# A fused decoder block on eight cores: first-free slots for the last down blocks, and eight low parts on VectorE

## What was changed

The eight tail blocks get their slots one by one: each takes the slot of 0 to 7 that comes free first (before: a fixed one). The split buffers of the first history weights, which lie over these slots, change their order to match, as do the waits on them; ScalarE makes the third history high part two down blocks later. One mixer product (`inputs(1)`) is issued one unit later. The low parts of the four plain blocks and of the first four down blocks are made by VectorE, at fixed places in its order, with a semaphore of their own.

```diff
-TAIL_SLOTS = {("down", c, q): 4 * (c - PAIRS + 2) + q for c in (PAIRS - 2, PAIRS - 1) for q in range(HALVES)}
+TAIL_BLOCKS = [("down", c, q) for c in (PAIRS - 2, PAIRS - 1) for q in range(HALVES)]
+TAIL_SLOTS = {}
...
-        elif what in TAIL_SLOTS:
-            n = TAIL_SLOTS[what]
+        elif what in TAIL_BLOCKS:
+            n = min((BLOCK_END[last[n]], n) for n in range(8) if n not in TAIL_SLOTS.values())[1]
+            TAIL_SLOTS[what] = n
...
+def tail_blocks_used(slots):
+
+    return max(BLOCK_AT[what] for what, n in TAIL_SLOTS.items() if n in slots) + 1
...
-LOW_ORDER = list(range(N_HEAD)) + PLAIN_HIGHS + [i for i in range(N_HEAD, N_BLOCKS) if i not in PLAIN_HIGHS]
-BLOCK_LOW = {i: n + 1 for n, i in enumerate(LOW_ORDER)}
+PLAIN_LOWS = PLAIN_HIGHS + [BLOCK_AT["down", 0, q] for q in range(HALVES)]
+LOW_ORDER = [i for i in range(N_BLOCKS) if i not in PLAIN_LOWS]
+BLOCK_LOW = {i: n + 1 for order in (LOW_ORDER, PLAIN_LOWS) for n, i in enumerate(order)}
...
-        raw_at += [rR + 4 * KB * n for n in range(4)] + [rSplit + 4 * KB * n for n in range(6)]
+        raw_at += [rR + 4 * KB * n for n in range(4)] + [rSplit + 4 * KB * n for n in (4, 5, 2, 3, 0, 1)]
...
-        split_at = [rR + 16 * KB] + [rSplit + 8 * KB * n for n in range(3)] + [rX + 24 * KB, rX + 16 * KB, rH + 24 * KB]
+        split_at = [rR + 16 * KB] + [rSplit + 8 * KB * n for n in (2, 1, 0)] + [rX + 24 * KB, rX + 16 * KB, rH + 24 * KB]
...
-                engine.wait_ge(S["block_used"], (LAST_UP, tail_block(PAIRS - 2, 1), tail_block(PAIRS - 2, 3), tail_block(PAIRS - 1, 1))[u] + 1)
+                engine.wait_ge(S["block_used"], tail_blocks_used((6 - 2 * u, 7 - 2 * u)) if u else LAST_UP + 1)
...
-                    pe.wait_ge(S["block_ready"], BLOCK_LOW[p21])
+                    pe.wait_ge(S["plain_block_ready"], BLOCK_LOW[p21])
...
-                pe.wait_ge(S["block_ready"], BLOCK_LOW[i])
+                pe.wait_ge(S["plain_block_ready" if i in PLAIN_LOWS else "block_ready"], BLOCK_LOW[i])
...
-                    if (kind, n, k) == ("gate_a", 1, 1):
+                    if (kind, n, k) == ("gate_a", 1, 2):
                         inputs(1)
...
-                    if what[2] < 2:
-                        high(what[2] + 1)
+                    if what[2] in (0, 2):
+                        high(1 + what[2] // 2)
...
-            for p in range(len(ADA_FIRST) * KD, ADA_HEAD - 4):
+            def plain_low(i):
+
+                n = BLOCK_SLOT[i]
+                dve.wait_ge(S["block_split"], BLOCK_HIGH[i])
+                dve.tensor_tensor(block_low[n][:, :], block_raw[n][:, :], block_high[n][:, :].bitcast(F32),
+                                  sub).then_inc(S["plain_block_ready"], 1)
+
+            first = len(ADA_FIRST) * KD
+            for p in range(first, first + 2):
+                ada_tile(p)
+            for i in PLAIN_LOWS[:2]:
+                plain_low(i)
+            for f in range(HEAD_F):
+                first_gated(f)
+            for i in PLAIN_LOWS[2:4]:
+                plain_low(i)
+            for p in range(first + 2, first + 4):
                 ada_tile(p)
             for f in range(HEAD_F):
-                first_gated(f)
-            for f in range(HEAD_F):
                 first_fg_low(f)
-            for p in range(ADA_HEAD - 4, ADA_HEAD):
+            for i in PLAIN_LOWS[4:]:
+                plain_low(i)
+            for p in range(first + 4, ADA_HEAD):
                 ada_tile(p)
```

More of the change, by code:

```diff
@@ L154, in placed_in_order @@
             out += [("down", f // 2 - 1, q) for q in range(HALVES)]
-    out += list(TAIL_SLOTS)
-    return [BLOCK_AT[what] for what in out]
+    return [BLOCK_AT[what] for what in out + TAIL_BLOCKS]
 def block_slots():
@@ L592, in block_kernel @@
               "x_scaled", "h_split", "h_ready", "h_summed", "h_sum_split", "h_sum_ready", "t1_ready",
-              "block_formed", "block_split", "block_ready", "block_used", "p1_copied", "up_summed", "silu_half0", "silu_half1",
+              "block_formed", "block_split", "block_ready", "plain_block_ready", "block_used", "p1_copied", "up_summed", "silu_half0", "silu_half1",
               "w_split", "w_low_ready", "unit_used",
```

## What the kernel has to compute

```python
def swiglu(h, w1, w3, w2):
    return (jax.nn.silu(h @ w1) * (h @ w3)) @ w2

h = modulate(rms_norm(x, g_ffn1[l]), sh1, sc1)
x = x + 0.5 * gt1[:, None, :] * swiglu(h, w1_a[l], w3_a[l], w2_a[l])   # D_FF = 2816
h = modulate(rms_norm(x, g_mix[l]), sh2, sc2)
x = x + gt2[:, None, :] * hybrid_mixer(h, w_in[l], ...)                # then a second swiglu
```

## Baseline

| what | value |
|---|---|
| timed runs, median (lowest to highest) | 1094.88 us (1063.88 to 1176.36) |
| the profiled execution's own time | 1044.13 us |
| its span, slowest core (all cores) | 1042.3 us (1038.8 to 1042.3) |
| TensorE busy | 973.4 us, 93% |
| VectorE, ScalarE, GpSimd busy | 69%, 37%, 31% |
| chain that ended last, TensorE's share | 79% |
| GpSimd low parts of blocks (L759) | 189 of 1454 ns mean |
| VectorE subtraction, 128x1024 (L1701) | 66 of 1222 ns mean |

### Profiler output for the unedited kernel

The page is one execution under the profiler, slowest core; times in us unless marked ns, Lnnn a source line. Parts: engine busy times, 40 slices in busy tenths (PEclk is TensorE's granted clock), DMA queues, the critical chain, the costliest instruction groups (busy, mean ns, idle before and its releaser), DMA issues.

```text
span 1042.3 us, 11597 instructions; the slowest of 8 cores (1038.8 to 1042.3 us)
## 1 busy us (share of the span) xinstructions
PE 973.4 (93%) x4296; PEld 748.4 (72%) x4296; DVE 717.9 (69%) x926; ACT 382.3 (37%) x605; POOL 325.9 (31%) x232
## 2 busy tenths in 40 slices
PE   1698999999999999999999999979999899989997
PEld 1486778888888888888887788857876434666775
DVE  3899876767667685766665664468973897676672
ACT  5424242231403222141325224338552004476562
POOL 0505295452425445342533533342302400000000
PEclk9999999999999999999999999989999899989999
DMA  9944024333433433433211211222147867969970
GB/s 264 305 142 162 31 73 140 122 121 117 127 120 113 151 115 119 129 114 110 67 55 41 71 41 51 62 101 102 61 132 243 275 197 235 274 224 322 337 234 20
DMA packets 50600, 149.04 MB, mean 143 GB/s; under 512 B 5616, under 2 KB 5744, under 8 KB 50544
## 3 DMA queue, kind: packets, MB, share of 16 engines
q1 hardware_dynamic: 49968, 146.82, 44.2%
q10 hardware_dynamic: 576, 1.48, 0.6%
HBM read 147.76 MB, written 0.52 MB: 142 GB/s over the span
## 4 chain that ended last, share of the span: by engine, by line
PE 79%; DVE 6%; POOL 2%; ACT 2%; issue 2%; DMA 0%; DVEq 0%; POOLq 0%; ACTq 0%
PE psum L913 33%; PE psum L930 19%; PE psum L807 12%; PE psum L979 10%; PE psum L860 1%; DVE x_res L1829 1%; POOL h_sums L768 1%; PE psum L991 1%; POOL block_low L759 1%; PE psum L1049 1%; POOL spare_sums L768 1%; DMA block_raw<-in_blocks 0%; PE psum L1100 0%; DVE n L1618 0%; PE psum L1005 0%
## 5 line engine op out<-in xcount | busy, mean ns | idle before, releaser
L759 POOL TENSOR_TENSOR block_low<-block_raw,block_high 128x512 fp32r<-128x512 f32 x189 | 269.2, 1454 | 398.2 <-DVE block_raw L1739 244.3
L1271 ACT ACTIVATE block_high<-block_raw 128x512 fp32r<-128x512 f32 x189 | 112.6, 625 | 194.0 <-DMA block_raw<-in_blocks 132.4
L1829 DVE SCALAR_TENSOR_TENSOR x_res<-psum,gate,x_res 128x1024 f32<-128x1024 f32 x88 | 112.6, 1282 | 71.0 <-PE psum L930 66.5
L930 PE MATMUL psum<-fg_high,block_high 128*128 128x512 f32 x352 | 110.1, 394 | 11.5 <-POOL block_low L759 7.5
L913 PE MATMUL psum<-h_high,block_high 128*128 128x512 f32 x304 | 118.4, 389 | 0.9 <-ACT up_sum L1553 0.9
L913 PE MATMUL psum<-h_low,block_high 128*128 128x512 f32 x304 | 118.3, 389 | 0.0
L913 PE MATMUL psum<-h_high,block_low 128*128 128x512 f32 x304 | 118.3, 389 | 0.0
L1632 DVE CUSTOM_DVE_ANT_0 ada_raw<-ada_raw,cond,cols 128x1024 f32<-128x1024 f32 x72 | 111.1, 1543 | 5.4 <-DMA ada_raw<-in_ada 4.9
L913 PE MATMUL psum<-h_sums,block_high 128*128 128x512 f32 x304 | 109.2, 389 | 1.5 <-POOL block_low L759 1.5
L930 PE MATMUL psum<-fg_low,block_high 128*128 128x512 f32 x352 | 108.9, 391 | 0.0
L930 PE MATMUL psum<-fg_high,block_low 128*128 128x512 f32 x352 | 108.8, 391 | 0.0
(11 more groups left out here) (305 smaller groups left out, 1552.9 us busy)
## 6 DMA issues: line engine op xcount, KB each, us to landing
raw<-in_stream SPq DMA_DIRECT2D x132, 512.0 KB, 8.5
ada_raw<-in_ada SPq DMA_DIRECT2D x72, 512.0 KB, 3.5
block_raw<-in_blocks SPq DMA_DIRECT2D x132, 256.0 KB, 2.9
x_res<-in_x SPq DMA_DIRECT2D x8, 512.0 KB, 11.6
cond<-in_cond SPq DMA_DIRECT2D x1, 512.0 KB, 15.2
b_rows<-in_b_rows ACTq DMA_DIRECT2D x1, 512.0 KB, 10.8
c_pad<-in_c_pad ACTq DMA_DIRECT2D x1, 512.0 KB, 4.3
out<-own_out SPq DMA_DIRECT2D x2, 256.0 KB, 2.1
```

Source lines behind the costliest of these rows:

```text
L759: pool.tensor_tensor(block_low[n][:, :], block_raw[n][:, :], block_high[n][:, :].bitcast(F32), ALU.subtract).then_inc(S["block_ready"], 1)
L930: last = pe.matmul(bank(4 + 2 * (n % 2) + half), w[:, at:at + P], x[:, slot, HALF * half:HALF * half + HALF], start=(k == 0 and part == 0) ...
L1271: act.activation(block_high[n][:, :], block_raw[n][:, :], ACT.Copy).then_inc(S["block_split"], 1)
L1829: dve.scalar_tensor_tensor(out=x_res[:, m, :], in0=banks(4 + 2 * (n % 2)), scalar=gate[0][:, m:m + 1], in1=x_res[:, m, :], op0=mul, op1=ad ...
```

## On the chip

The edit saved 1.6% of the run time.

The changed kernel takes 1027.45 us (median of 8 runs, 1026.97 to 1029.0), the kernel before 1044.73 us over its 8 runs; the ratio is 0.984, 95% interval 0.983 to 0.985. That is 17.3 us or 1.6% less, clear of noise and inside the 2% band. The three times of before that were shown first (1063.88 to 1176.36 us) were the high ones of its eight; the other five lie between 1043.62 and 1045.05 us.

The account below looks back on a forecast made before the run. TensorE, busy 93% of the span, was taken as the bound; 6.3 + 1.8 + 3.4 + 2.0 = 13.5 us, taken as 12 us. From the timed median of 1094.88 us it expected about 1078 us, between 1034 and 1100 us.

Parts of the forecast that it names:

- The sum of 12 us gained: Whole kernel: terms of 13.5 us, taken as 12 us of 1044.13 us because VectorE's token sums may give some back.
- tail, with its slow products: First tail block: its 6.3 us gap should go, and the twelve matmuls behind it give back some 1.8 us.
- gap ahead of the first plain product: VectorE's first gated product: two tiles move behind it, 4.6 us, two subtractions before it, 1.2 us; 3.4 us gained.
- waits for GpSimd, less what VectorE gives back: First down group and first up product: most of 1.2 and 1.5 us goes, 2.0 us; token sums may give some back.
- the moved inputs product: Mixer: the moved input product has no gap of its own that could be named, so it counts as zero.
- The feared loss: History weight splits wait for later tail blocks; history product late by about 10 us net, 1105 us; slower by over 2%: 0.04.

Follow-up runs that it names:

- the last run: The changed kernel with the second inputs product put back at its place of before, one weight unit earlier: 1050.65 us, ratio 0.988 to the kernel before.

## Afterwards

### Why the prediction was right in direction and wrong in time

**The main cause.** The fixed slot of the first tail block was the largest cost in reach. That block could be loaded only when the very last up product had been done; load, high part and low part then stood in TensorE's way for 6.3 us, and the twelve products behind ran in 4.57 us instead of 2.76 us. In the changed kernel the stretch from the last up product to the history takes 46.15 us instead of 55.0 us, 8.85 of the 17.3 us gained. Swapping this block's slot with the fourth's in the kernel before, and nothing else, took that stretch to 48.9 us, and cores at a granted clock of 0.98 or more from 1038.5 to 1033.1 us on one chip. Fixed slots put back into the changed kernel made the wait return (6.3 us on the core shown) and the stretch 8.3 us longer. The prediction said 6.3 + 1.8 = 8.1 us. Its mechanism was right, and its size 0.75 us short. The 6.3 us are those of the slowest core; on the eight cores the wait was 4.7 to 6.6 us, 5.2 us in the median, and the slow products cost 2.2 us in the median over the first 24. What the prediction did not have is that waits for residuals in the tail would fall as well, by 1.1 us. The swap alone did not do that; which other part of the change did was not tested.

**Where the steps failed.** The forecast of 1078 us, between 1034 and 1100 us, failed first at the base of the time, told last below. The sum of 12 us gained failed in the terms beside the tail's:

| term | prediction | measured |
|---|---|---|
| tail, with its slow products | 8.1 | 8.85 |
| gap ahead of the first plain product | 3.4 | 5.1 |
| slow products behind that gap | none | 2.0 |
| waits for GpSimd, less what VectorE gives back | 2.0 - 1.5 | -1.25 |
| the moved inputs product (measured: all of the mixer) | 0 | 2.85 |
| sum | 12 | 17.55 |

**The step that failed in the sum: the zero for the moved product.** The prediction said that this product had no gap that it could name. The view of waits had the line, 4.2 us on VectorE at L1066, and L1066 is that product. One weight unit later the wait is 2.5 us. Behind the longer one the granted clock fell: of the kernel before on core 0 and the changed kernel on core 0, TensorE's timelines around it are

```profile
822.61 2.09 PE L1066 MATMUL psum<-u_rows,b_rows 32*128 32x128 f32 x32 [4.19 <-DVEq L2079]
824.63 19.41 PE L979 MATMUL psum<-raw,h 128*128 128x512 f32 x40
```

```profile
808.20 1.17 PE L1073 MATMUL psum<-u_rows,b_rows 32*128 32x128 f32 x32 [2.47 <-DVEq L2102]
809.30 15.72 PE L986 MATMUL psum<-raw,h 128*128 128x512 f32 x36
```

The granted clock was 0.86 from 822 to 845 us before, and 1.00 from 808 to 828 us after. The same 32 small products took 2.09 us and 1.17 us. On three of the eight cores of the changed kernel the clock stays up and the mixer gains 4.2 us or more; on the other five it still falls behind the 2.5 us and the gain is 2.2 to 2.9 us. The median is 2.85 us, and all of it lies in the stretch around this product: from the first inputs product to the first halo product it took 33.85 us before and 30.7 us after. With the product alone put back into the changed kernel, the wait was 4.2 us again, and up to the tenth of the 40 matmuls behind it 2.15 of 3.1 us were lost again. The last microsecond of the 3.1 stays open; the lengths of the slow stretches differ from core to core.

**The gap ahead of the first plain product was mis-sized.** The sum took 3.4 us for the gated product: two tiles moved behind it, two subtractions put before it, at the old durations. The gap that went was 5.1 us. What remained ahead got shorter, because the low parts had left GpSimd: one tile 1.28 us instead of 2.28 us, the 128x4 operation 0.15 us instead of 1.24 us. That is 2.1 us, less 0.57 us for which VectorE then waits for ScalarE: 3.4 + 1.5 = 4.9 us. The Trainium skill, in "SBUF — State Buffer", section "Who interferes with whom", says that a VectorE instruction with two SBUF inputs contends with a GpSimd instruction that reads SBUF, and that the order of issue decides which of the two blocks. The traces agree: the tiny operation took 1.24 us in both kernels that make the low parts on GpSimd, the one before and the changed one with them put back, and 0.15 us in the changed one. Which of the two effects alone would have done is only estimated. With the low parts back on GpSimd the gated product could start about 0.2 us later than it does, with all four tiles first about 2 us later. So the new order alone would have closed nearly all of the gap, and relieving GpSimd alone about 3 of the 5 us. Both variants showed no gap on a chip whose head products ended 3 to 4 us later, so this was not measured at full clock.

**The slow products behind that gap had no price.** The prediction priced them at the tail and not here. After the 5.0 us wait the granted clock was 0.66 for 5 us, and the stretch from the first plain product to the first down product took 15.65 us; with the clock at 1.00 it takes 13.65 us. This is 2.0 us more of the gain.

**The waits for GpSimd gave nothing, and VectorE gave time back.** The prediction set 2.0 us for the 1.2 us and 1.5 us waits, and 1.5 us of loss for the token sums on VectorE. The 1.5 us at the first up product stays 1.4 us; the chain that ends in it runs over sums and low parts on GpSimd that start from VectorE's token sums. The 1.2 us wait in the first down group had a residual of VectorE right behind GpSimd's low part: on one core of the kernel before the same wait already stands for the residual, and on the cores at 0.91 to 0.93 it was 1.3 us for GpSimd with the eight low parts put back there, and 1.3 us for the residual in a variant with them on VectorE. In the changed kernel VectorE is later still, seen from TensorE: the first down product comes 6.6 us earlier (99.7 us, before 106.3 us), the token sums ahead of the residuals only 1.8 us earlier (101.94 us, before 103.74 us). So TensorE waits 3.5 us in that group instead of 2.6 us, and from the first down product to the first up product it takes 34.3 us instead of 33.05 us. That is 1.25 us lost where the prediction had 0.5 us gained.

**The feared loss did not show.** The prediction's strongest way to the other side was a history split that waits for later tail blocks. TensorE has no wait there in the changed kernel.

**The time itself missed by its base.** 12 us off the profiled execution's 1044.13 us is 1032 us, 0.5% from the 1027.45 us measured. The prediction set that aside and worked from the 1094.88 us median of three widely spread runs. That median less 12 us is 1083 us; the further 5 us down to 1078 us have no term. Its range had a lower end, 1034 us, above the result. The kernel before takes 1044.73 us in the median of its eight runs. The profiled execution, with all eight cores within 0.4% and a granted clock of 0.98, was the better base.

### What to carry to other kernels

When a ring of buffers is cut over to a new set of loads, give each the slot that frees first, and look above all at the first one: one late slot costs a load plus everything made from it, with the matmul engine idle. Give every line of the view of waits a name before calling a moved instruction free. When work leaves an engine that shares operand traffic with another, reprice also the instructions that stay. Where TensorE waits for two things that come at about the same time, taking one away gains nothing. Build the time on the execution whose rows were read.

### What the runs showed of the hardware

- After a gap of 6.3 us on TensorE twelve products took 4.57 us and not 2.76 us, with a granted clock of 0.50 in their first 2.5 us; after 4.2 us, 32 small ones took 2.09 us and not 1.17 us, and the clock fell on all eight cores; after 2.5 us it fell on five of eight cores and not on three. The granted clock was 0.66 from 805 to 810 us behind a 4.2 us gap in the last run; in the same run it later fell to 0.81, from 820 to 830 us, with TensorE busy all the time. By the Trainium skill, "TensorE: Matmul & The Clock Gate", section "What's actually happening", the array's default is the lower of its two rates, 1.2 and 2.4 GHz, and activity releases it. The traces agree for the falls behind the gaps, after which the clock comes back to 1.00 while TensorE works; the 0.81 is a different fall.
- A 128x4 VectorE operation took 1.24 us beside a GpSimd subtraction and 0.15 us alone; the tile operation 2.28 and 1.28 us; the angle operation in the tail 1.45 and 0.70 us. The residual operation beside them, with one of its large inputs in PSUM, kept its 1.28 us.
- On a chip where the granted clock was lower throughout, the head and the mixer part of the change could not be seen in the time (1144.65 us with the tail undone, 1144.63 us before), while the fixed slot of the first tail block cost 6.3 us of the tail on the cores at 0.92 and 7.1 us on those at 0.85.
